# Hybrid decoder layer on 8 cores: two x blocks wait until the head of x has landed, and the norm weights go by another queue

**Profile.** The page is one execution under the profiler, slowest core; times in us unless marked ns, Lnnn a source line. Parts: engine busy times, 40 slices in busy tenths (PEclk is TensorE's granted clock), DMA queues, the critical chain, the costliest instruction groups (busy, mean ns, idle before and its releaser), DMA issues.

```text
span 431.5 us, 8602 instructions; the slowest of 8 cores (426.2 to 431.5 us)
## 1 busy us (share of the span) xinstructions
PE 405.5 (94%) x3539; PEld 382.3 (89%) x3539; DVE 187.8 (44%) x547; ACT 143.7 (33%) x306; POOL 50.9 (12%) x94
## 2 busy tenths in 40 slices
PE   0999999998999999979999899889999999999996
PEld 0999999997999999858788667879999999999886
DVE  1664043046031112676993561177666555100284
ACT  3564646120030000454774234235333333311141
POOL 1320090030100011251201000030000000000030
PEclk9999999999899999988999999999999999999999
DMA  7778733152431169199999822999888888889401
GB/s 185 221 204 281 205 98 92 43 171 66 152 99 57 42 133 277 52 285 275 282 329 346 309 94 72 300 313 335 290 288 284 286 274 266 271 289 296 158 2 51
DMA packets 29750, 87.07 MB, mean 202 GB/s; under 512 B 4052, under 2 KB 11416, under 8 KB 28304
## 3 DMA queue, kind: packets, MB, share of 16 engines
q1 hardware_dynamic: 28128, 77.20, 57.4%
q0 software_dynamic: 1584, 9.34, 7.1%
HBM read 85.03 MB, written 1.49 MB: 200 GB/s over the span
## 4 chain that ended last, share of the span: by engine, by line
PE 83%; DVE 9%; DMA 4%; ACT 1%; issue 1%; SPq 1%; DVEq 0%; ACTq 0%
PE pp L586 31%; PE pp L904 29%; PE pp L678 3%; DMA w_ple<-in_w_ple 3%; PE pp L732 3%; PE pp L706 3%; PE pp L637 3%; DMA w_raw<-in_w_c 2%; PE pp L752 2%; PE pp L611 1%; DVE probs L1376 1%; PE pp L769 1%; DVE sq_sum L1593 1%; PE pp L885 1%; DVE scaled L1600 1%
## 5 line engine op out<-in xcount | busy, mean ns | idle before, releaser
L586 PE MATMUL pp<-w_hi,x_lo 128*128 128x256 f32 (+1 forms) x184 | 52.0, 283 | 0.0
L586 PE MATMUL pp<-w_hi,x_hi 128*128 128x256 f32 (+1 forms) x184 | 51.9, 282 | 0.0
L586 PE MATMUL pp<-w_lo,x_hi 128*128 128x256 f32 (+1 forms) x184 | 51.9, 282 | 0.0
L586 PE MATMUL pp<-x_hi,w_hi 128*128 128x344 f32 (+1 forms) x144 | 47.3, 328 | 2.0 <-DVE qp L1326 2.0
L586 PE MATMUL pp<-x_hi,w_lo 128*128 128x344 f32 (+1 forms) x144 | 46.6, 324 | 0.0
L586 PE MATMUL pp<-x_lo,w_hi 128*128 128x344 f32 (+1 forms) x144 | 46.6, 324 | 0.0
L904 PE MATMUL pp<-xg,table 128*128 128x134 f32 x368 | 43.5, 277 | 0.0
L904 PEld LDWEIGHTS pp<-xg,table 128*128 128x128 f32 x368 | 42.8, 189 | 0.0
L1200 ACT ACTIVATE conv<-up,taps 128x134 f32<-128x134 f32 x44 | 21.7, 498 | 49.3 <-DVE up L1622 49.3
L1073 ACT ACTIVATE probs<-probs,neg_max 128x1024 f32<-128x1024 f32 x16 | 18.4, 1149 | 59.0 <-DVE neg_max L1376 59.0
L586 PEld LDWEIGHTS pp<-w_hi,x_hi 128*128 128x128 f32 x184 | 34.9, 190 | 0.0
(11 more groups left out here) (259 smaller groups left out, 696.9 us busy)
## 6 DMA issues: line engine op xcount, KB each, us to landing
table<-in_w_up SPq DMA_DIRECT2D x22, 512.0 KB, 4.9
tw_l<-in_w_up SPq DMA_DIRECT2D x16, 512.0 KB, 5.1
w_raw<-in_w_kv SPq DMA_DIRECT2D x20, 256.0 KB, 5.2
xn<-in_x_rows SPq DMA_DIRECT2D x8, 512.0 KB, 5.3
table<-forget_rows SPq DMA_DIRECT2D x8, 512.0 KB, 9.2
table<-in_bias_b SPq DMA_DIRECT2D x8, 512.0 KB, 16.0
table<-in_w_down SPq DMA_DIRECT2D x8, 512.0 KB, 4.5
x_raw<-in_x_t SPq DMA_DIRECT2D x7, 514.0 KB, 6.9
```

Source lines behind the costliest of these rows:

```text
L586: ins = nc.tensor.matmul(out, a[p], b[q], start=first and part == 0, stop=last and part == 2)
```

**Starting point.**

| what | before |
|---|---|
| time, median of 3 | 431.64 us |
| time of the profiled execution | 433.33 us |
| its span, slowest core (core 2) | 431.5 us |
| spans of the 8 cores | 426.2 to 431.5 us |
| TensorE busy | 405.5 us (94%) |
| VectorE busy | 187.8 us (44%) |
| ScalarE busy | 143.7 us (33%) |
| TensorE idle before its first matmul | 9.9 us |
| TensorE share of the chain that ended last | 83% |
| DMA share of that chain | 4% |

**Computes.**

```python
def rmsnorm(x, g):
    xf = x.astype(jnp.float32)
    y = xf * lax.rsqrt(jnp.mean(xf * xf, axis=-1, keepdims=True) + RMS_EPS)
    return (y * g.astype(jnp.float32)).astype(x.dtype)

def project(x, g, w_in, b_f):
    bsz, t = x.shape[:2]
    z = jnp.einsum('btd,de->bte', rmsnorm(x, g), w_in)
    aq, ak, av, af, bq, bk, bv = jnp.split(z, SPLIT_POINTS, axis=-1)
...
```

**Modification.** SyncE waits for the head of x to land before it issues x blocks 1 and 2 and all that follows. The transfer of gains is no longer the first on SyncE's queue; POOL issues it, ahead of its memsets, on its own queue.

```diff
-            sp.dma_start(gains[:, :, :], d["gains"]).then_inc(sem("gains_loaded"), 16)
-
             sp.dma_start(x_raw[:, 0, 0:HEAD_COLS], d["x_t"][0][:, 0:HEAD_COLS]).then_inc(sem("x_head_loaded"), 16)
             load_w(0)
             sp.dma_start(x_raw[:, 0, HEAD_COLS:], d["x_t"][0][:, HEAD_COLS:]).then_inc(sem("x_loaded0"), 16)
+            sp.wait_ge(sem("x_head_loaded"), 16)
             load_x(1)
             load_x(2)
             load_w(1)
...
         @block.gpsimd
         def _(pool):
+            pool.dma_start(gains[:, :, :], d["gains"]).then_inc(sem("gains_loaded"), 16)
             nc.gpsimd.memset(q_halo[:, :], 0.0).then_inc(sem("halo_cleared"), 1)
```

**Effect.** New time over old: 0.9959, so close to no change.

The changed kernel takes 430.9 us (median of 11 runs), the kernel before 433.39 us in the same comparison; the ratio is 0.9959 with a 95% interval of 0.9941 to 0.9976. One run of each kernel fell into a slower state (463.71 and 465.55 us), so the ratio rests on the other ten, whose means are 431.06 and 432.86 us. That is 1.8 us, small but clear of the uncertainty; the two medians lie 2.5 us apart and overstate it. The 431.64 us stated ahead was the median of the first three runs of the kernel before; the same ratio applied to it gives 429.9 us.

What follows compares the result with a forecast made beforehand. The prediction took the arrival of the first weight block, w_raw 0, to bound the kernel; TensorE starting 1.4 us earlier gave 431.6 - 1.4 = 430.2 us, with a range of 428.9 to 431.9 us.

Steps and rivals of the forecast that it cites:

- The start carries to the end: TensorE's start: each microsecond won there should move the whole chain, which follows TensorE almost to the end.
- The start comes 1.4 us earlier: First matmul: head rounded by 7.6 us, weights by 8.3 us, TensorE starting near 8.5 us instead of 9.90 us.
- Moving gains out of the front of the queue is worth the 0.46 us of its issue: SyncE's queue: without the small gains transfer ahead, head and first weights are issued about 0.46 us earlier.
- The blocks behind share the engines with the first weights: First weights: if x blocks behind share engines, w_raw 0 lands near 7.2 us, winning 1.9 us; if strictly ordered, 0.46 us.
- POOL's queue limits the start: Gains on POOL's queue: issued from 0.75 us, landing near 6.9 us, as a 4 KB transfer there took 6.1 us.
- Blocks 1 and 2 are issued near 6 us and land about as before: x blocks held until the head lands: issued near 6 us, they should land near 11.5 us, about as before.
- The supply behind has 2 us of slack: Later weights: TensorE reaches k = 4 at 24.1 us, w_lo 2 is ready at 22.07 us; a 1.4 us earlier start fits.

**Why the prediction was right, and where its sizes were off.**

The main cause of the measured outcome: TensorE's start sets the end, since from its first matmul on TensorE waited for nothing in the first 40 us on 7 of 8 cores of the kernel before (0.2 us on the eighth), and the change brought the start from 9.22 to 7.58 us in the mean of the 8 cores (k = 1, the second block of x, from 14.14 to 12.66 us). The kernel took a ratio of 0.9959 (0.9941 to 0.9976) of the time before, 1.8 us less. Each half of the change brings about half of that. With the wait alone the first matmul came at 7.68 us, but the held x blocks went out late, TensorE waited for block 1 on 7 of 8 cores, the mean span of the cores fell by 1.1 us, and the ratio was 0.9984 (0.9962 to 1.0006). With gains moved alone the head and the weights landed early, but gains themselves landed at 7.4 us, the first matmul came at 8.80 us, the mean span fell by 0.8 us, and the ratio was 0.9984 (0.9965 to 1.0002).

- **The start carries to the end: right.** With the first matmul held back by 2.45 us (ScalarE rounding the head of x four times) and the first transfers as in the full change, the time rose by 2.1 us and the mean span of the cores by 2.5 us.
- **The start comes 1.4 us earlier: right in kind, the size not read from enough cores.** It was worked out from core 2, which started at 9.90 us, while the 8 cores started between 8.46 and 10.30 us. Core 2 gained 2.9 us (6.96 us after), the mean 1.64 us. That the forecast of 1.4 us lies near the mean is partly luck, two misses that offset each other: the start before was taken 0.7 us too late for the mean, and the start after, forecast for 8.5 us, 0.9 us too late.
- **Moving gains out of the front of the queue is worth the 0.46 us of its issue: wrong in size.** The head landed at 4.4 us instead of 6.0 us, in the full change and with gains moved alone alike. With the wait alone it was 5.7 us, so it is the place of gains and not the wait that does it: 1.3 us with the wait and 1.6 us without it, of which 0.46 us are the earlier issue. In the kernel before core 2's DMA engines moved 34 GB/s from 2 to 4 us while they were 93% busy, after it 260 GB/s. Gains are 20 KB over 128 partitions, 160 bytes each. The Trainium skill, DMA: Bandwidth & Descriptors, section Specifications, gives 512 bytes as the least transfer for line rate, and the rows of gains lie under that. But the trace puts the loss elsewhere: from 2.8 to 4 us no packet under 512 bytes started on core 2, and the 18 larger ones that did took some 0.94 us each, against 0.09 us with the head first. With gains issued by ScalarE on a queue of its own, the head landed at 4.5 us. So what costs is the place of gains ahead of the head on one queue; what makes the large packets behind them slow stays open.
- **The blocks behind share the engines with the first weights: right.** With the wait alone the weights landed 1.2 us behind the head, without either half 2.4 us; with gains moved it was 1.3 us with the wait and 1.8 us without. The forecast landing at 7.2 us was late, since the head itself was forecast too late; they landed at 5.7 us.
- **POOL's queue limits the start: right, and milder.** Gains were forecast for 6.9 us, from an issue at 0.75 us and a small transfer of POOL later in the run that took 6.1 us. They were issued at 1.29 us and landed at 6.2 us, 4.9 us later. They were the last to land on all 8 cores. Issued by ScalarE they landed at 4.65 us, and the first matmul came 0.86 us earlier. The Trainium skill, DMA: Bandwidth & Descriptors, section Latency and other measured facts, has about 1 us to the first byte for a transfer issued by GpSimd (POOL) and 0.6 us for one by SyncE or ScalarE. The rows here give landings: the whole difference was 1.5 us, of which 0.54 us was that POOL issued later (1.29 against 0.75 us) and 0.36 us that its issue took longer (0.76 against 0.40 us). That leaves 0.6 us, in the same direction as the page's 0.4 us.
- **Blocks 1 and 2 are issued near 6 us and land about as before: wrong, and it matters.** Since the head landed 1.6 us earlier, block 1 was issued from 3.6 to 5.5 us and reached ScalarE at 9.6 us in the mean, against 10.8 us before. Even so TensorE waited 0.2 to 0.8 us for it on 3 of 8 cores. Had it landed as before, the wait would have been longer, as with the wait alone, where it reached ScalarE at 10.9 us, k = 1 came at 13.53 us and TensorE waited up to 2.1 us.
- **The supply behind has 2 us of slack: right on 7 cores, wrong on the slowest.** (The forecast had TensorE at k = 4 at 24.1 us; its rows, k = 1 at 15.52 us and 2.93 us for each k, give 24.3 us, which changes nothing.) On the slowest core TensorE stood 2.6 us before its ninth token tile, because VectorE empties the PSUM banks only after its work on a weight block that landed at 32.84 us. The prediction looked at what TensorE waits for through the semaphores of x and w, and not at what stands ahead of the copies in VectorE's program. Of 48 core traces, 8 each of the two kernels and of the four variants run beside them, only this one shows it; it was not tested apart.

**What to carry to other kernels.**

At the start of a kernel, put what the first matmul needs at the head of the queue, and keep bulk transfers back until the first of it has landed, but look at the next block as well: a wait moves the stall to the next thing that is read, unless its trigger comes early too. A tiny transfer ahead of a large one can cost more than its issue, and on a slower queue it can become the last to land; look up which landing ended the wait, not which one is largest. For gains of a microsecond, read the same moment on all cores and compare means.

**What the runs showed of the hardware.**

The same 20 KB became another number of packets on another queue. The pages' DMA queue lines before and after (slowest core):

```profile
DMA packets 29750, 87.07 MB, mean 202 GB/s; under 512 B 4052, under 2 KB 11416, under 8 KB 28304
...
q1 hardware_dynamic: 28128, 77.20, 57.4%
q0 software_dynamic: 1584, 9.34, 7.1%
```

```profile
DMA packets 29638, 87.07 MB, mean 202 GB/s; under 512 B 3924, under 2 KB 11304, under 8 KB 28192
...
q1 hardware_dynamic: 27984, 77.17, 56.1%
q0 software_dynamic: 1616, 9.36, 7.1%
```

q1 is SyncE's queue and q0 POOL's: gains were 144 packets on the first and are 32 on the second, and those under 512 bytes went from 4052 to 3924. And a transfer of 20 KB took 1.9 us from issue to landing in the mean of the cores when it stood alone at the front (0.75 to 2.66 us), 3.9 us on ScalarE's queue beside the head and the weights, 4.9 us on POOL's beside the same, and 6.1 us on POOL's with two more x blocks in flight. On POOL's queue the same small transfer took 1.2 us longer for two blocks more in flight. The small packets of gains ahead of a large transfer on one queue went with slow first packets of that transfer, 0.94 against 0.09 us each on core 2, though the small packets themselves had all started by then.
